# Order of the first units, and who computes the squares, token sums and own copy of x, in an eight-core hybrid decoder layer

## The diff under test

- `EARLY` goes from (4, 6) to (8, 0): all eight units of the first kv tile lead. After them come pairs: two own, two kv, four own, two kv, two own, two kv, and so on, with about 1.7 own units for one kv unit.
- x piece q is issued by SP before the load of unit q (was 2q), and step `x_piece` q stands behind unit q-1 for every q.
- ScalarE no longer writes `xS` (line 893); it squares the piece's 640 columns with one ACTIVATE Square (signal `x_sq`). GpSimd writes `xS` with one multiplication by the broadcast gain (signal `x_own`) and does none of lines 1409 to 1413.
- The token sums are by TensorE: at unit 8, 16 matmuls (one for a chunk) of a 128x32 block of ones with the 320 columns of squares, chunk c into output rows of the 32-column part c % 4 of bank 7. ScalarE copies the 128x320 result, and the own 64 columns once more, to `x_rows`. At unit 9, in a step of its own (`x_means`), three matmuls of `x_rows` with a column of 4/128 make the sums that lines 1574 to 1577 made before; VectorE and GpSimd go on as before.
- The step that empties the first kv tile stands three units behind the tile's end (`FIRST_V = 3`).
- For units 0 to 6 ScalarE and VectorE split only the unit itself, from unit 7 on six ahead.
- The load into the room on `x_raw` waits for `x_lo`, `x_sq` and `x_own`.

```diff
-EARLY = (4, 6)
+EARLY = (8, 0)
-X_SUMS_AT = 16
+X_SUMS_AT = 8
+X_MEANS_AT = 9
+FIRST_V = 3
...
-            while done < len(units) and done <= n + min(AHEAD, n + 1):
+            while done < len(units) and done <= n + AHEAD * (n >= X_PIECES - 1):
...
-        sc.empty(t, "done_v", "act", br=br)
+        sc.empty(t, "done_v", "act", later=FIRST_V * (br == 0), br=br)
...
-    x_steps = [Step("x_piece", ("x_hi", "x_lo") + ("x_total",) * (q == X_PIECES - 1), ("pool",), q=q) for q in range(X_PIECES)]
+    x_steps = [Step("x_piece", ("x_hi", "x_sq", "x_lo", "x_own"), q=q) for q in range(X_PIECES)]
-        sc.add(phase0[max(q - 1, 2 * q - 1 - AHEAD)], 0, x_steps[q])
+        sc.add(phase0[q - 1], 0, x_steps[q])
...
-    x_done = [(x_steps[-1], "x_lo"), (x_steps[-1], "x_total")]
+    x_done = [(x_steps[-1], "x_lo"), (x_steps[-1], "x_sq"), (x_steps[-1], "x_own")]
...
-                    if u.pos % 2 == 0 and u.pos < 2 * X_PIECES:
-                        x_piece(u.pos // 2)
+                    if u.pos < X_PIECES:
+                        x_piece(u.pos)
...
-                        copy(xS[:, c, :], x_raw[:, c, SEQ:], scale=gcols[:, c:c + 1])
                         ins = copy(xT_hi[:, c, :], x_raw[:, c, 0:SEQ], scale=gcols[:, c:c + 1])
                     ins.then_inc(sem["x_hi"], 1)
+                    nc.scalar.activation(x_sq[:, q, :], x_raw[:, q, :], ACT.Square).then_inc(sem["x_sq"], 1)
+                elif k == "x_sums":
+
+                    act.wait_ge(sem["x_summed"], s.past(s, "x_summed"))
+                    copy(x_rows[:, 0:TOKENS], X_ROWS)
+                    copy(x_rows[:, TOKENS:], X_ROWS[:, SEQ:]).then_inc(sem["x_rows"], 1)
...
-                    sq = x_sq[:, q, :]
-                    nc.gpsimd.tensor_tensor(sq[:, :, 0:TOKENS], x_raw[:, q, :], x_raw[:, q, :], ALU.mult)
-                    nc.gpsimd.tensor_tensor(sq[:, :, TOKENS:], x_raw[:, q, SEQ:], x_raw[:, q, SEQ:], ALU.mult)
-                    for c in range(max(q.start, 1), q.stop):
-                        fence()
-                        ins = nc.gpsimd.tensor_tensor(x_sq[:, 0, :], x_sq[:, 0, :], x_sq[:, c, :], ALU.add)
+                    nc.gpsimd.tensor_tensor(xS[:, q, :], x_raw[:, q, SEQ:], gcols[:, q].unsqueeze(2).to_broadcast([P, PIECE, OWN]),
+                                            ALU.mult).then_inc(sem["x_own"], 1)
...
-                    pe.wait_ge(sem["x_total"], s.past(s["of"], "x_total"))
+                    pe.wait_ge(sem["x_sq"], s.past(s["of"], "x_sq"))
+                    pe.wait_ge(sem["x_own"], s.past(s["of"], "x_own"))
+                    for c in range(KD):
+                        row = c % 4 * (P // 4)
+                        ins = nc.tensor.matmul(X_ROWS[row:row + P // 4, :], ones[:], x_sq[:, c, :], start=c < 4, stop=c >= KD - 4, skip_group_check=True)
+                    ins.then_inc(sem["x_summed"], 1)
+                elif k == "x_means":
+                    pe.wait_ge(sem["x_rows"], s.past(s["of"], "x_rows"))
                     for t in range(TT + 1):
-                        ins = nc.tensor.matmul(X_SUMS[:, t:t + 1], x_sq[:, 0, t * P:(t + 1) * P], ones[:], start=True, stop=True)
-                    ins.then_inc(sem["x_summed"], 1)
+                        ins = nc.tensor.matmul(X_SUMS[:, t:t + 1], x_rows[:, t * P:(t + 1) * P], share[:], start=True, stop=True)
+                    ins.then_inc(sem["x_meant"], 1)
```

More of the change, by code:

```diff
@@ L128 @@
 for _engine, _signals in {
-        "act": "hi free_act comb fill_act fill_hi gn_tanh gates gate exped pt_out o_free hid_tanh ff_tanh x_hi",
+        "act": "x_sq x_rows hi free_act comb fill_act fill_hi gn_tanh gates gate exped pt_out o_free hid_tanh ff_tanh x_hi",
         "dve": "lo free_dve fill_dve lat_ms lat_scaled shared_key k_scaled gn_sig negmax probs hid_made cmp_ms "
                "cmp_normed h_ms h_rstd x_lo x_ms gains",
-        "pool": "lat_rstd k_rstd k_roped q_ready flat_made cmp_rstd h_pow x_total x_rstd",
-        "pe": "used filled scored turned valued x_summed"}.items():
+        "pool": "lat_rstd k_rstd k_roped q_ready flat_made cmp_rstd h_pow x_own x_rstd",
+        "pe": "used filled scored turned valued x_summed x_meant"}.items():
     for _signal in _signals.split():
@@ L281, in add, with empty @@
         return step
-    def empty(self, tile, kind, how, **about):
+    def empty(self, tile, kind, how, later=0, **about):
         signals = {"act": ("free_act",), "dve": ("free_dve",), "own": ("comb", "free_dve")}[how]
         tile.done = Step(kind, signals, tile=tile, free=signals[-1], **about)
-        return self.add(tile.last, 0, tile.done, dve=EMPTY_DVE * (how == "own"), sp=EMPTY_DVE)
+        return self.add(tile.last, later, tile.done, dve=EMPTY_DVE * (how == "own"), sp=EMPTY_DVE)
     def fill(self, unit, delay, kind, end, makes=(), **about):
@@ L588, in schedule @@
         sc.empty(t, "done_down", "own", n=n).engines["sp"] = None
-    x_steps = [Step("x_piece", ("x_hi", "x_lo") + ("x_total",) * (q == X_PIECES - 1), ("pool",), q=q) for q in range(X_PIECES)]
+    x_steps = [Step("x_piece", ("x_hi", "x_sq", "x_lo", "x_own"), q=q) for q in range(X_PIECES)]
     first = x_steps[:1]
     for q in range(1, X_PIECES):
-        sc.add(phase0[max(q - 1, 2 * q - 1 - AHEAD)], 0, x_steps[q])
+        sc.add(phase0[q - 1], 0, x_steps[q])
     for c in range(KD):
-        sc.made["x", c] = sc.made["xs", c] = (x_steps[c * X_PIECES // KD], "x_lo")
-    sc.x_sums = sc.add(phase0[X_SUMS_AT], 0, Step("x_sums", ("x_summed", "x_ms", "x_rstd"), of=x_steps[-1]))
+        sc.made["x", c] = (x_steps[c * X_PIECES // KD], "x_lo")
+        sc.made["xs", c] = (x_steps[c * X_PIECES // KD], "x_own")
+    x_sums = sc.add(phase0[X_SUMS_AT], 0, Step("x_sums", ("x_summed", "x_rows"), of=x_steps[-1]))
+    sc.x_means = sc.add(phase0[X_MEANS_AT], 0, Step("x_means", ("x_meant", "x_ms", "x_rstd"), of=x_sums))
     sc.add(phase0[CONSTS_AT + 6], 0, Step("constants", (), ("pe",)))
@@ L680, in build @@
         eps = sb("eps", [P, 4])
-        ones = sb("ones", [P, 1])
+        ones = sb("ones", [P, P // 4])
+        share = sb("share", [P, 1])
         msx, rx, hx, nx = (sb(n, [P, 4]) for n in ("msx", "rx", "half_rx", "norm_rx"))
@@ L747, in build @@
         b1, b2 = biases[:, 0:HID_K + HID_V], biases[:, HID_K + HID_V:]
-        x_sq = over("x_sq", [P, KD, SEQ + P], F32, 88)
+        x_sq = over("x_sq", [P, KD, TOKENS], F32, 88)
+        x_rows = over("x_rows", [P, SEQ + P], F32, 108)
         g_query = over("g_query", [P, 2, DK], F32, 116)
@@ L760, in build @@
         ps = [ctx.enter_context(nc.psum_tensor(f"ps{b}", [P, N], F32)) for b in range(8)]
-        X_SUMS = ps[6][:, 0:3]
+        X_SUMS, X_ROWS = ps[6][:, 0:3], ps[7][:, 0:TOKENS]
         S, TP, OP = ps[4], ps[5], ps[6][:, 0:P]
@@ L891, in _ @@
                     for c in range(q.start, q.stop):
-                        copy(xS[:, c, :], x_raw[:, c, SEQ:], scale=gcols[:, c:c + 1])
                         ins = copy(xT_hi[:, c, :], x_raw[:, c, 0:SEQ], scale=gcols[:, c:c + 1])
                     ins.then_inc(sem["x_hi"], 1)
+                    nc.scalar.activation(x_sq[:, q, :], x_raw[:, q, :], ACT.Square).then_inc(sem["x_sq"], 1)
[3 more added lines that the diff above has]
+                    copy(x_rows[:, TOKENS:], X_ROWS[:, SEQ:]).then_inc(sem["x_rows"], 1)
                 elif k == "done_v":
                     act.wait_ge(sem["used"], s.past(s["tile"].last, "used"))
-                    act.wait_ge(sem["x_rstd"], s.past(sc.x_sums, "x_rstd"))
+                    act.wait_ge(sem["x_rstd"], s.past(sc.x_means, "x_rstd"))
                     for t in range(TT):
@@ L1114, in _ @@
                     ins.then_inc(sem["x_lo"], 1)
-                elif k == "x_sums":
-                    dve.wait_ge(sem["x_summed"], s.past(s, "x_summed"))
+                elif k == "x_means":
+                    dve.wait_ge(sem["x_meant"], s.past(s, "x_meant"))
                     nc.vector.tensor_scalar(msx[:, 0:3], X_SUMS, 1.0 / D, EPS, ALU.mult, ALU.add).then_inc(sem["x_ms"], 1)
@@ L1399, in _ @@
             nc.gpsimd.memset(ones[:], 1.0)
+            nc.gpsimd.memset(share[:], 4.0 / P)
             nc.gpsimd.memset(eps[:], EPS)
@@ L1405, in _ @@
                     q = quarter(s["q"])
+                    if s["q"] == 0:
+                        pool.wait_ge(gcols_in, 16)
                     pool.wait_ge(x_in[s["q"]], 16)
-                    sq = x_sq[:, q, :]
-                    nc.gpsimd.tensor_tensor(sq[:, :, 0:TOKENS], x_raw[:, q, :], x_raw[:, q, :], ALU.mult)
-                    nc.gpsimd.tensor_tensor(sq[:, :, TOKENS:], x_raw[:, q, SEQ:], x_raw[:, q, SEQ:], ALU.mult)
-                    for c in range(max(q.start, 1), q.stop):
-                        fence()
-                        ins = nc.gpsimd.tensor_tensor(x_sq[:, 0, :], x_sq[:, 0, :], x_sq[:, c, :], ALU.add)
-                    if "x_total" in s.signals:
-                        ins.then_inc(sem["x_total"], 1)
-                elif k == "x_sums":
```

(3 more changed lines are left out.)

## The program it belongs to

```python
xn = rmsnorm(x, attn_norm_g)        # x * rsqrt(mean(x*x) + eps) * g, per token
proj = xn @ w_in                    # 2048 x 12336 columns, one combined projection
# cq, ckv, kr, q_nsa, kc, vc, ks, vs, kw, vw, g_nsa, g_merge = split(proj)
# MLA attention and NSA attention (compressed, selected, window), gated and merged
h = x + (sig(g_mla) * y_mla + sig(g_nsa) * y_nsa) @ w_out
out = h + SwiGLU(rmsnorm(h))
```

## The kernel as it stood

| | |
|---|---|
| median of 3 runs | 1020.77 us (1019.82 to 1021.36) |
| the profiled execution's own time | 1017.15 us |
| its span on the slowest core (core 5) | 1015.3 us |
| spans of the 8 cores | 1007.2 to 1015.3 us |
| TensorE busy, weight loads | 865.8 us (85%), 415.6 us |
| VectorE, ScalarE, GpSimd busy | 289.4, 251.4, 115.0 us |
| read from HBM | 313.11 MB, 309 GB/s over the span |
| DMA queue of SP | 94.6% of 16 engines' span |

### Profiler output for the unedited kernel

The page is one execution under the profiler, slowest core; times in us unless marked ns, Lnnn a source line. Parts: engine busy times, 40 slices in busy tenths (PEclk is TensorE's granted clock), DMA queues, the critical chain, the costliest instruction groups (busy, mean ns, idle before and its releaser), DMA issues.

```text
span 1015.3 us, 11001 instructions; the slowest of 8 cores (1007.2 to 1015.3 us)
## 1 busy us (share of the span) xinstructions
PE 865.8 (85%) x4110; PEld 415.6 (41%) x4110; DVE 289.4 (29%) x556; ACT 251.4 (25%) x559; POOL 115.0 (11%) x207
## 2 busy tenths in 40 slices
PE   5759999999999989999999999976767666667676
PEld 3436667766766545566534444311111111111111
DVE  5515344342423224555434322211111111111000
ACT  4223333343333334343323321110000000000000
POOL 6710002230100233222200000000000000000000
PEclk9779999999999999999999999999999999999999
DMA  9599999899999999968999999999999999999997
GB/s 268 164 277 308 302 270 321 280 327 325 327 328 295 293 315 328 318 228 294 288 337 314 338 323 334 323 336 325 326 334 331 331 330 327 334 322 337 321 343 253
DMA packets 91664, 314.12 MB, mean 309 GB/s; under 512 B 10335, under 2 KB 10591, under 8 KB 91547
## 3 DMA queue, kind: packets, MB, share of 16 engines
q1 hardware_dynamic: 91531, 312.89, 94.6%
q10 hardware_dynamic: 80, 0.52, 0.2%
HBM read 313.11 MB, written 0.26 MB: 309 GB/s over the span
## 4 chain that ended last, share of the span: by engine, by line
PE 54%; DMA 39%; POOLq 2%; POOL 1%; issue 1%; DVE 1%; SPq 1%; ACT 1%; DVEq 0%
PE ps L1552 23%; DMA more_raw<-w_half 19%; DMA whi_raw<-w_half 8%; PE ps L1542 7%; DMA raw<-w_half 7%; PE ps L1543 7%; PE ps L1544 7%; DMA raw<-w_shared 5%; PE ps L1658 4%; PE ps L1524 3%; POOLq L1382 2%; PE ps L1693 2%; POOL x_sq L1413 1%; POOL x_sq L1410 0%; SPq L841 0%
## 5 line engine op out<-in xcount | busy, mean ns | idle before, releaser
L1552 PE MATMUL ps<-more_raw,hS 128*64 128x512 f32 x432 | 117.1, 620 | 49.8 <-DMA more_raw<-w_half 49.1
L1542 PE MATMUL ps<-whi,xT_hi 128*128 128x384 f32 (+2 forms) x320 | 124.0, 387 | 7.6 <-DVE wlo L1096 6.7
L1544 PE MATMUL ps<-whi,xT_lo 128*128 128x384 f32 (+2 forms) x320 | 119.0, 372 | 0.0
L1096 DVE TENSOR_TENSOR wlo<-raw,whi 128x1024 fp32r<-128x1024 f32 (+2 forms) x68 | 77.0, 1137 | 109.6 <-ACT whi L858 109.5
L858 ACT ACTIVATE tmp<-ps 64x512 f32<-64x512 f32 (+2 forms) x71 | 33.3, 469 | 287.6 <-PE ps L1552 286.9
L858 ACT ACTIVATE whi<-raw 128x1024 fp32r<-128x1024 f32 (+2 forms) x68 | 64.7, 954 | 110.1 <-DMA raw<-w_shared 106.1
L1543 PE MATMUL ps<-wlo,xT_hi 128*128 128x384 f32 (+2 forms) x232 | 86.8, 374 | 0.0
L1552 PE MATMUL ps<-raw,xS 128*64 128x384 f32 (+2 forms) x328 | 72.1, 556 | 13.6 <-DVE xT_lo L1112 13.6
L1542 PEld LDWEIGHTS ps<-whi,xT_hi 128*128 128x128 f32 x320 | 62.0, 194 | 45.1 <-issue 22.3
L1552 PEld LDWEIGHTS ps<-more_raw,hS 128*64 128x64 f32 x432 | 22.2, 135 | 140.7 <-DMA more_raw<-w_half 118.3
L1544 PEld LDWEIGHTS ps<-whi,xT_lo 128*128 128x128 f32 x320 | 62.0, 194 | 6.8
(11 more groups left out here) (254 smaller groups left out, 1092.1 us busy)
## 6 DMA issues: line engine op xcount, KB each, us to landing
more_raw<-w_half SPq DMA_DIRECT2D x152, 512.0 KB, 19.2
raw<-w_shared SPq DMA_DIRECT2D x112, 512.0 KB, 9.3
more_raw<-w_shared SPq DMA_DIRECT2D x109, 512.0 KB, 10.0
raw<-w_shared SPq DMA_DIRECT2D x80, 384.0 KB, 10.0
raw<-w_half SPq DMA_DIRECT2D x54, 512.0 KB, 18.7
whi_raw<-w_half SPq DMA_DIRECT2D x45, 512.0 KB, 18.9
more_raw<-w_shared SPq DMA_DIRECT2D x32, 384.0 KB, 9.5
whi_raw<-w_shared SPq DMA_DIRECT2D x15, 512.0 KB, 13.4
```

The lines of the kernel that those rows point to most:

```text
L1096: nc.vector.tensor_tensor(raw_of(u, wlo), raw_of(u, raw), hi_of(u).bitcast(F32), ALU.subtract).then_inc(sem["lo"], 1)
L1542: nc.tensor.matmul(dst, x_hi, w_hi, start=first and not (shared and t), stop=False, skip_group_check=shared)
L1544: ins = nc.tensor.matmul(dst, x_lo, w_hi, start=False, stop=last, skip_group_check=shared)
L1552: ins = nc.tensor.matmul(dst, x, w_hi, start=c0 + c < 2, stop=c0 + c >= tile.chunks - 2, skip_group_check=True)
```

## Timing with the edit

New time over old: 0.9825, so faster.

The kernel after takes 1002.6 us (median of 4 runs, 1001.8 to 1018.7), the kernel before 1020.3 in the same comparison: ratio 0.9825, 95% interval 0.9805 to 0.9844, a gain of 17.7 us. One run of the four, 1018.7 us, was a disturbed one, in which one die ran at a lower clock, and is left out of the ratio. The profiled execution took 1002.87 us; its slowest core is core 2 with a span of 1001.1 us.

A forecast was written before the change was run, and what follows sets the result against it. The first phase was taken as nearly balanced between DMA and TensorE, with the span's end DMA-bound. DMA hole 11.8 us plus 5.3 us of ring idle time gave 17 us: 1020.8 - 17 = 1003.8 us, range 996.5 to 1014.

The forecast's parts named there:

- What bounds the kernel; what goes: DMA hole from 35 to 47.5 us, from SP's 18.9 us wait for x_total, goes: 11.8 us; new wait costs nothing.
- TensorE's start and the suppliers: First kv unit starts at 10.6 us, eighth ends at 35.5; DMA, ScalarE and TensorE all run at 2.8 us a unit.
- The sums: At unit 8, the 16 token-sum matmuls take 4.8 us (2.4 to 9.4); the wait for x_rows is about 0.5 us.
- Rival (e): The four parts of the sums run one after another, costing 4.6 us of TensorE's lead; counted within the forecast's 0.45.
- Unit 23: TensorE ends unit 23 at 65.7 us, against 80.3 us before; from unit 20 on it follows loads.
- forecast lead of 23 us: TensorE's stream at unit 23: 14.6 us earlier plus 8.4 us more work done; cannot all be had.
- The sum: DMA lead 11.8 us plus 5.3 us of ring idle time gives 17 us gain, no more behind 213 us.
- ring idle time: From 80 to 213 us DMA engines idle 8.0 us because the ring is full; two thirds, 5.3 us, taken as gain.
- Rival (a): Only the hole closes, idle time of 80 to 213 us stays: gain 9 to 13 us, 1009.5; chance 0.22.
- (b): DMA idle goes wholly, also that of 213 to 340 us: gain 20 to 23 us, 999.5; chance 0.12.
- (c): ScalarE becomes the bound, hole half kept: gain 3 to 8 us, 1015; needs a square of 2 us; chance 0.12.
- (d): Slower: TensorE's waits from unit 20 to about 213 us drop its clock, about 3 us each; 1028 with eight; chance 0.07.

The follow-up runs named there:

- the hole put back: Kernel after, with SP holding load 18, the first into the room on x_raw, until unit 13 is used; 1011.0 us, ratio 0.9908.
- the order alone: Kernel before with the change's unit order and look-ahead, GpSimd still squaring and adding, sums at unit 16; 1012.5 us, ratio 0.9925.
- the sums alone: All of the change but the order: EARLY (4, 6), x pieces every second unit, sums at units 16 and 17; 1015.5 us against 1020.6, ratio 0.9953.
- late constants: Kernel after with the constants issued before the load at unit 36 instead of 20 (CONSTS_AT = 36); 1002.6 us, ratio 0.9831.
- GpSimd busy: Kernel after with GpSimd's 128x640 squaring of each piece back, ahead of xS, into a place nobody reads; 1002.3 us, ratio 0.9828.

## Afterwards

### Why the prediction was right, and where it was not

The time (1002.6 for 1003.8), the sign and the range held. Its steps:

- *What bounds the kernel; what goes.* SP's wait for `x_total` was the hole, and it went. Nothing took its place: the three signals in its stead cost nothing, though in the old order the one for ScalarE's square would have cost SP 9.8 us. The run with the hole put back prices it at 8.4 us. GpSimd did not quite work without a pause before: it stood 7.7 us for pieces of x, and with the order alone, which brings the pieces earlier, SP waits 11.0 us for `x_total` where it waited 18.9.
- *TensorE's start and the suppliers.* 10.6 us forecast, 10.2 measured; end of the eighth unit 35.5 against 35.2; the square 0.78 against 0.72 us. The four suppliers keep TensorE fed without one wait up to 55.6 us.
- *The sums.* 4.8 us taken, 2.3 measured, at the cheap end (2.4). The rule of the Trainium skill (TensorE: Matmul & The Clock Gate, "Measured speedup vs the span model"), 2.38 times for three column parts, gave an estimate of about 3 us; the four parts here gave 3.8 times, so the measurement is nearer to the count of parts. The wait for `x_rows` was forecast at 0.5 us; on the matmuls it doesn't show, the weight load ahead of them has 0.6. Rival (e) is refuted. Of its price, 4.6 us of TensorE's lead were forecast and 6.5 measured; that it leaves the time nearly as it is held, with 1.7 us, within the intervals.
- *Unit 23.* 65.7 forecast, 67.6 measured: the wait for unit 20's load came as said, and is the larger part of the difference. The place before was misread: 80.3 us is the end of unit 25, with 16 own units done, and unit 23 with 14 ended at 78.9. The forecast lead of 23 us should therefore have been 21.6.
- *The sum.* For the whole change its two terms held. The DMA lead of 11.8 us was 12.1 at 80 us on the slowest core (10.7 by the mean of the cores), and with the 5.3 us of ring idle time it was to be 17.1 at 213 us, where 16.4 are measured on that core (16.2 by the mean). The step that failed is the reasoning under the first term: that the DMA stream's lead arrives in any case, "between 11.8 and 19.8 us by 213 us", and that TensorE alone brings nothing. With the sums alone a DMA lead of 8.2 us at 80 us (mean of the cores) shrinks to 5.3 and the gain is 5.1; with the order alone a lead of nothing grows to 5.2 and the gain is 8.1. What decides is TensorE's lead (the prediction's 23, measured 19.8), as TensorE is the slower stream behind 80 us, and the DMA stream puts a ceiling on it. In the kernel after, both leads are large, and so the sum didn't depend on which of them counts; that much of its success is luck. The same reasoning missed for either part: 1006 to 1010 us for the sums (measured 1015.5) and 1013 to 1017 for the order (1012.5), and for the hole put back 1013 to 1019 (1011.0).
- *Rival (a)*, only the hole closes: the idle time from 80 us on did shrink, 0.94 to 0.98. *(b)* TensorE's 23 as the ceiling: no, the gain was 17.7 and with a larger lead 17.2. *(c)* ScalarE the bound: refuted by the square. *(d)* the falls of the clock: one fall after the wait at unit 20, and in 80 to 201 us a granted clock of 1.00, so it didn't come. What the Trainium skill (TensorE: Matmul & The Clock Gate, "HAM oscillation") tells is about waits at every step, and TensorE here doesn't wait at every step; with late constants, where it waited more, the stretch from 80 to 120 us has 0.91.

### What to carry to other kernels

In this streaming kernel with a full ring, a stall early in the DMA queue and the time it costs were two different sizes. Before such a sum is made, ask of the stretch behind the stall which stream is the slower one there, and count the work that this one has done at its start; take the other stream's lead as a ceiling. Two parts that are each worth little alone (5 and 8 us) can be worth more together (17.7) when each removes waits that would hide the other's gain.

### What the hardware showed that I had not expected

- Bytes equal, busy share not: SP's DMA queue moved 312.89 MB in both kernels, and its packets took 94.6% of 1015.3 us before and 97.4% of 1001.1 us after, 960 and 975 us. A higher DMA share is thus not all recovered idle time.
- GpSimd's multiplication for `xS` (128x128) took 0.40 us in six of eight pieces and 1.26 and 1.39 us in the other two, at the same form:

```profile
11.99 1.39 POOL L1421 TENSOR_TENSOR xS<-x_raw,gcols 128x128 f32<-128x128 f32 x1 [1.71 <-DMA x_raw<-xT]
14.89 0.40 POOL L1421 TENSOR_TENSOR xS<-x_raw,gcols 128x128 f32<-128x128 f32 x1 [1.51 <-DMA x_raw<-xT]
```

- VectorE's `xT_lo` with a gain column and two tensors from SBUF took 993, 832 and 493 ns in three kernels (before, GpSimd busy, after), in which GpSimd was busy for 20.3, 17.5 and 5.1 of the 25 us from 5 to 30 us.
